# Attention: half-array score and value products, and the rests of two head groups transposed into one bank

**Profiler page.** One profiled execution on the slowest core, in us unless ns is written; L12 is line 12 of the kernel. 1 busy time (PEld: TensorE's weight loads), 2 busy tenths in 40 slices (PEclk: granted clock), 3 DMA queues, 4 the chain that ended last, 5 costly groups with the idle time before them and its releaser, 6 DMA issues.

```text
span 2396.4 us, 41386 instructions
## 1 busy us (share of the span) xinstructions
PE 2322.3 (97%) x16368; PEld 1897.3 (79%) x16368; DVE 1440.1 (60%) x1994; ACT 795.2 (33%) x1265; POOL 411.2 (17%) x401
## 2 busy tenths in 40 slices
PE   7999999999999999999999999788999999999999
PEld 6888877787788888888888788446888888888887
DVE  4444567776347656655765823873465576567655
ACT  5111235444233322332333422563243233323323
POOL 0000011121232111211111400432321111111110
PEclk9999989999999999999999999999999999999999
DMA  3231100002111121111111110001111111121113
GB/s 127 71 140 58 45 11 4 3 3 100 53 43 55 44 62 53 44 53 53 53 50 54 48 53 27 1 0 40 40 53 53 53 53 44 52 61 44 53 53 88
DMA packets 167185, 119.30 MB, mean 50 GB/s; under 512 B 3662, under 2 KB 164260, under 8 KB 166564
## 3 DMA queue, kind: packets, MB, share of 16 engines
q1 hardware_dynamic: 164284, 100.65, 14.2%
q0 software_dynamic: 2736, 17.04, 1.9%
q10 hardware_dynamic: 56, 0.01, 0.0%
HBM read 106.68 MB, written 10.49 MB: 49 GB/s over the span
## 4 chain that ended last, share of the span: by engine, by line
PE 93%; DVE 4%; issue 1%; ACT 1%; DMA 0%; SPq 0%; DVEq 0%; ACTq 0%
PE ps L280 35%; PE ps L404 25%; PE ps L397 15%; PE ps L1189 2%; PE ps L1211 1%; PE ps L1962 1%; PE ps L2314 1%; DVE probs L1991 1%; PE ps L296 1%; PE ps L351 1%; DVE softmax_stats L1996 1%; PE ps L1248 1%; PE ps L1931 1%; PE ps L1726 1%; PE ps L1387 1%
## 5 line engine op out<-in xcount | busy, mean ns | idle before, releaser
L235 ACT CAST w_hi<-w_raw 128x1024 fp32r<-128x1024 f32 x180 | 189.3, 1052 | 813.6 <-PE ps L280 594.1
L764 DVE TENSOR_TENSOR residual<-residual,ps 128x512 f32<-128x512 f32 x448 | 299.6, 686 | 159.6 <-PE ps L404 155.8
L280 PE MATMUL ps<-h_hi,w_hi 128*128 128x512 f32 x1232 | 383.1, 392 | 4.8 <-DVE h_lo L647 3.7
L280 PE MATMUL ps<-h_lo,w_hi 128*128 128x512 f32 x1232 | 379.9, 389 | 0.0
L280 PE MATMUL ps<-h_hi,w_lo 128*128 128x512 f32 x1232 | 379.3, 389 | 0.0
L280 PEld LDWEIGHTS ps<-h_hi,w_hi 128*128 128x128 f32 x1232 | 229.2, 188 | 52.9 <-issue 4.5
L280 PEld LDWEIGHTS ps<-h_hi,w_lo 128*128 128x128 f32 x1232 | 231.3, 188 | 48.6
L280 PEld LDWEIGHTS ps<-h_lo,w_hi 128*128 128x128 f32 x1232 | 231.3, 188 | 48.6
L239 DVE TENSOR_TENSOR w_lo<-w_raw,w_hi 128x1024 fp32r<-128x1024 f32 x180 | 224.6, 1248 | 26.8 <-ACT w_hi L235 26.8
L732 POOL TENSOR_TENSOR w_sums_raw<-w_raw 128x256 f32<-128x256 f32 x64 | 52.0, 813 | 1067.3 <-DMA w_raw<-in_mlp_down 647.6
L397 PE MATMUL ps<-h_hi,w_hi 128*128 128x512 f32 x512 | 199.2, 389 | 0.0
(11 more groups left out here) (389 smaller groups left out, 4012.9 us busy)
## 6 DMA issues: line engine op xcount, KB each, us to landing
w_raw<-in_mlp_up SPq DMA_DIRECT2D x64, 512.0 KB, 4.1
w_raw<-in_mlp_down SPq DMA_DIRECT2D x64, 512.0 KB, 3.4
w_raw<-in_w_in_ab SPq DMA_DIRECT2D x26, 512.0 KB, 3.8
w_raw<-in_w_qkv SPq DMA_DIRECT2D x10, 512.0 KB, 3.9
x_in_tile<-in_x POOLq DMA_DIRECT2D x8, 512.0 KB, 7.3
x_spill<-residual POOLq DMA_DIRECT2D x1, 4096.0 KB, 12.6
w_raw<-in_w_out_ab SPq DMA_DIRECT2D x8, 512.0 KB, 3.9
w_raw<-in_w_o SPq DMA_DIRECT2D x8, 512.0 KB, 3.9
```

The lines of the kernel that those rows point to most:

```text
L235: nc.scalar.copy(WH[:, slot], WR[:, slot]).then_inc(w_hi, 1)
L280: m = nc.tensor.matmul(acc(a_slot, half), ww, xx[:, k, half * HALF:(half + 1) * HALF], start=first, stop=last)
L764: dn_dve.done(TT(xk, xk, PS[:, bank_n, :], ALU.add), step)
```

**Starting point.**

- median of 3 runs: 2397.38 us (2395.8 to 2399.34)
- the profiled execution: 2398.16 us, span 2396.4 us
- TensorE, VectorE, ScalarE, GpSimd busy: 97%, 60%, 33%, 17% of the span
- chain that ended last: TensorE 93%, VectorE 4%, issue 1%, ScalarE 1%
- granted clock, mean: 0.992 of full speed
- attention, from the last score group of the first tile to the output projection: about 1503.5 to 1639.6 us

**Reference program.**

```python
D_MODEL, SEQ, CHUNK, WINDOW = 1024, 1024, 64, 128
N_HEADS, N_KV_HEADS, HEAD_DIM = 16, 2, 64

def swa_sink_mixer(h, w_qkv, q_gain, k_gain, sinks, w_o):
    ...  # q (16 heads), k, v (2 heads) from h @ w_qkv; q and k RMS-normed
    k_band = jnp.concatenate([shift_chunks(k, d) for d in offsets], axis=2)
    v_band = jnp.concatenate([shift_chunks(v, d) for d in offsets], axis=2)
    scores = jnp.einsum("bcqkgd,bcskd->bckgqs", q, k_band) * (HEAD_DIM ** -0.5)
    ...  # bias = -slope * distance, NEG_INF outside own and previous chunk
    scores = jnp.where(valid[None, :, None, None, None, :], scores + bias, NEG_INF)
    m = jnp.maximum(jnp.max(scores, axis=-1, keepdims=True), sink)
    p = jnp.exp(scores - m)
    denom = jnp.sum(p, axis=-1, keepdims=True) + jnp.exp(sink - m)
    o = jnp.einsum("bckgqs,bcskd->bcqkgd", p / denom, v_band)
    return o.reshape(bsz, s, N_HEADS * HEAD_DIM).astype(h.dtype) @ w_o
```

**Modification.**

- The key lies in both row halves, without zeros. Each head's score is a product over 64 rows and 192 columns; the two heads of a pair use different row halves and different banks.
- The rests of an even and an odd group share bank 5: the even group's last 128 columns are transposed whole, the rest landing in rows 64 to 127; the odd group's 64 columns are transposed into rows 0 to 63. ScalarE copies the bank once per pair of groups (VectorE did it once per group). The transposes of the probabilities use banks 4, 6, 7, 4 in place of bank 4 alone.
- The rest value products run over 64 rows, with the values of the rest in a tile of their own (`VREST`, transposed and copied once at the start). The output of the groups lies in banks 6 and 7 by group parity, and the output copies follow it.
- The attention loop is unrolled on TensorE alone.

```diff
@@ score products
             for j in two:
-                m = nc.tensor.matmul(score_banks(tile, g)[:, j].rearrange("p (a m) -> p a m", a=2), q[:, 2 * g + j],
-                                     K2[:, g // 2, :, bass.ds(tile * P, WIN)], start=True, stop=True)
-            sc_pe.done(m, f"sc{g}")
+                for par in two:
+                    rows = half_rows(par)
+                    m = nc.tensor.matmul(score_banks(tile, g)[:, par, WIN * j:WIN * j + WIN], q[rows, 2 * g + j],
+                                         K2[rows, g // 2, bass.ds(tile * P, WIN)], start=True, stop=True)
+                    if j:
+                        sc_pe.done(m, f"sc{g}{'ab'[par]}")
+
+        TA_BANK = (4, 6, 7, 4)
 
         def probs_transposes(t, tile, s, g):
             if g:
                 p_pool.wait(t, tile, f"p{g}")
             else:
-                pv_dve.wait(t, tile, f"p{g}")
-            if g > 0:
-                pv_act.wait(t, tile, f"e{g - 1}")
-                pv_dve.wait(t, tile, f"e{g - 1}")
+                pv_dve.wait(t, tile, "p0")
+            if g == 3:
+                pv_act.wait(t, tile, "e0")
+            elif at_start(tile, 1):
+                t.wait_ge(v_rest, 2)
+            else:
+                pv_act.wait(t, tile - 1, ("r1", "o0", "o1")[g])
+            if g == 2:
+                pv_act.wait(t, tile, "r0")
             for j in range(4):
-                m = nc.tensor.transpose(bank(4)[:, j], probs(tile, s, g)[:, j, 0:P], ident)
+                m = nc.tensor.transpose(bank(TA_BANK[g])[:, j], probs(tile, s, g)[:, j, 0:P], ident)
             pv_pe.done(m, f"ta{g}")
             for j in range(4):
-                m = nc.tensor.transpose(bank(5)[0:RH, j], probs(tile, s, g)[:, j, P:WIN], ident)
+                if g % 2 == 0:
+                    m = nc.tensor.transpose(bank(5)[:, j], probs(tile, s, g)[:, j, WIN - P:WIN], ident)
+                else:
+                    m = nc.tensor.transpose(bank(5)[0:RH, j], probs(tile, s, g)[:, j, P:WIN], ident)
             pv_pe.done(m, f"tb{g}")
@@ value products
-            for kv in range(NKV):
-                for n, pt in enumerate((PTA, PTB)):
-                    for par in two:
-                        o = PS[RH * par:RH * par + RH, 6 + kv].rearrange("p (a m) -> p a m", m=P)
-                        m = nc.tensor.matmul(o, VST[:, s, n, RH * kv:RH * kv + RH], pt[:, 8 * kv + par:8 * kv + 8:2],
-                                             start=n == 0, stop=n == 1)
-            pv_pe.done(m, "pv")
+            for g in range(4):
+                pv_act.wait(t, tile, ("e1", "e2", "e2", "r1")[g])
+                for par in two:
+                    nc.tensor.matmul(out_of(g, par), VST[:, s, 0, RH * (g // 2):RH * (g // 2) + RH],
+                                     PTA[:, 4 * g + par:4 * g + 4:2], start=g < 2, stop=False, skip_group_check=True)
+            for kv in range(NKV):
+                for par in two:
+                    for half in two:
+                        m = nc.tensor.matmul(out_of(2 * kv + half, par),
+                                             VST[half_rows(1 - half), s, 1, RH * kv:RH * kv + RH],
+                                             PTB[half_rows(1 - half), kv, par:4:2],
+                                             start=False, stop=True, skip_group_check=True)
+                        if kv:
+                            pv_pe.done(m, f"pv{2 * par + half}")
@@ VectorE: the four copies of the rests are gone
-                    else:
-                        rest_copy(dve, old, g - 1)
-                        if new is None and g == 3:
-                            split_lo(dve, 0, STAGE["wo"][0])
...
+                        if new is None:
+                            split_lo(dve, 0, STAGE["wo"][0])
...
-            if old is not None:
-                rest_copy(dve, old, 3)
@@ ScalarE
+            if at_start(old, 1):
+                v_rest_act(act)
             for g in range(4):
...
-                    pv_act.done(nc.scalar.copy(PTA[:, 4 * g:4 * g + 4], bank(4)), f"e{g}")
+                    pv_act.done(nc.scalar.copy(PTA[:, 4 * g:4 * g + 4], bank(TA_BANK[g])), f"e{g}")
+                    if g % 2:
+                        pv_pe.wait(act, old, f"tb{g}")
+                        pv_act.done(nc.scalar.copy(PTB[:, g // 2], bank(5)), f"r{g // 2}")
@@ values, once at the start
-            for n in range(9):
-                m = nc.tensor.transpose(bank((6, 7, 5)[n // 4])[:, n % 4], VP[:, P * n:P * n + P], ident)
+            for n in range(NT):
+                m = nc.tensor.transpose(bank(6 + n // 4)[:, n % 4], VP[:, P * n:P * n + P], ident)
+            m.then_inc(v_tr, 1)
+            for n in range(NT):
+                nc.tensor.transpose(bank(4 + n // 4)[:, n % 4], VP[:, P * n + RH:P * n + P + RH], ident)
+            for n in range(NT):
+                m = nc.tensor.transpose(bank(4 + n // 4)[0:RH, n % 4], VP[:, P * n + P:P * n + P + RH], ident)
             m.then_inc(v_tr, 1)
@@ TensorE's program
-            attention(t, round_pe)
+            attention_unrolled(t, round_pe)
```

More of the change, by code:

```diff
@@ L160, in hybrid_trunk @@
     Q = at("q_then_o", [KD, S], 120)
-    K2 = at("k_zero_padded", [NKV, 2, S + RH], 152)
+    K2 = at("k_both_halves", [NKV, S + RH], 152)
     VP = at("v_padded", [S + 2 * RH], 169.5)
@@ L166, in hybrid_trunk @@
     VST = at("v_window", [2, 2, P], 43)
-    VTOK = at("v_token_major", [9, P], 190.5)
+    VTOK = at("v_token_major", [NT, P], 190.5)
+    VREST = at("v_rest_twice", [NT, P], 198.5)
     PP = at("probs", [2, NQ, WIN], 50)
     PTA = at("probs_t_a", [NQ, P], 74)
-    PTB = at("probs_t_b", [NQ, P], 82)
+    PTB = at("probs_t_b", [NKV, 4, P], 82)
     STA = at("softmax_stats", [2, 6, NQ], 195.25)
@@ L1820, in qkv_dve @@
                 rows = slice(RH * kv, RH * kv + RH)
-                m = nc.vector.scalar_tensor_tensor(K2[rows, kv, kv, RH:RH + S], STB[0][rows], VT[rows, V_KG:V_KG + 1],
+                m = nc.vector.scalar_tensor_tensor(K2[rows, kv, RH:RH + S], STB[0][rows], VT[rows, V_KG:V_KG + 1],
                                                    acc_banks67[rows], ALU.mult, ALU.mult)
@@ L1853, in v_tokens_dve, with v_rest_act @@
             dve.wait_ge(v_tr, 1)
-            for n in (0, 1, 2):
-                rows = 4 if n < 2 else 1
-                nc.vector.tensor_copy(VTOK[:, 4 * n:4 * n + rows], bank((6, 7, 5)[n])[:, 0:rows]).then_inc(v_tok, 1)
+            for n in two:
+                nc.vector.tensor_copy(VTOK[:, 4 * n:4 * n + 4], bank(6 + n)).then_inc(v_tok, 1)
+        v_rest = sem("v_rest_token_major")
+        def v_rest_act(act):
+            act.wait_ge(v_tr, 2)
+            for n in two:
+                nc.scalar.copy(VREST[:, 4 * n:4 * n + 4], bank(4 + n)).then_inc(v_rest, 1)
         q_pool = Track("q_tile_copied", ["q"])
-        v_pool = Track("v_tile_copied", ["v"])
+        v_pool = Track("v_tile_copied", ["own", "rest"])
         p_pool = Track("probs_pool", ["p1", "p2", "p3"])
-        sc_pe = Track("score_pe", [f"sc{g}" for g in range(4)])
-        pv_pe = Track("value_pe", [f"t{w}{g}" for g in range(4) for w in "ab"] + ["pv"])
+        sc_pe = Track("score_pe", [f"sc{g}{half}" for g in range(4) for half in "ab"])
+        pv_pe = Track("value_pe", [f"t{w}{g}" for g in range(4) for w in "ab"] + ["pv0", "pv1", "pv2", "pv3"])
         sc_dve = Track("score_dve", [f"{w}{g}" for g in range(4) for w in ("b", "max", "neg")] + ["sink"])
-        pv_dve = Track("value_dve", ["den", "rcp", "p0", "e0", "e1", "e2", "e3"])
+        pv_dve = Track("value_dve", ["den", "rcp", "p0"])
         sc_act = Track("score_act", [f"e{g}" for g in range(4)] + ["sink"])
-        pv_act = Track("value_act", [f"e{g}" for g in range(4)] + ["o0", "o1"])
-        ptb_zero, nsnk_ok = sem("probs_rest_zero"), sem("minus_sinks_ready")
+        pv_act = Track("value_act", ["e0", "e1", "r0", "e2", "e3", "r1", "o0", "o1"])
+        nsnk_ok = sem("minus_sinks_ready")
         slopes = [2.0 ** (-8.0 * (h + 1) / NQ) for h in range(NQ)]
@@ L1881, in q_tile @@
             if not at_start(tile, 2):
-                sc_pe.wait(pool, tile - 2, "sc3")
+                sc_pe.wait(pool, tile - 2, "sc3b")
                 waited(pool, "pool")
@@ L1895, in first_pool @@
             q_tile(pool, 1, 1)
-            q_pool.wait(pool, 1, "q")
-            nc.gpsimd.memset(PTB[RH:P], 0.0).then_inc(ptb_zero, 1)
-            pool.wait_ge(ptb_zero, 1)
         def v_tile(pool, tile, s):
             if not at_start(tile, 2):
-                pv_pe.wait(pool, tile - 2, "pv")
+                pv_pe.wait(pool, tile - 2, "pv3")
                 waited(pool, "pool")
-            v_pool.done(nc.gpsimd.tensor_copy(VST[:, s], VTOK[:, bass.ds(tile, 2), :]), "v")
+            for n, (v, step) in enumerate(((VTOK, "own"), (VREST, "rest"))):
+                v_pool.done(nc.gpsimd.tensor_copy(VST[:, s, n], v[:, bass.ds(tile, 1), :].rearrange("p a n -> p (a n)")),
+                            step)
```

(45 more changed lines are left out.)

**Effect.** The edit saved 1.1% of the run time.

| | before | after |
|---|---|---|
| median, runs side by side | 2398.36 us (2395.8 to 2407.29, 4 runs) | 2374.39 us (2370.96 to 2382.81, 4 runs) |
| ratio, 95% interval | | 0.9893 [0.9873, 0.9913] |
| the profiled execution | 2398.16 us, span 2396.4 | 2370.96 us, span 2369.2 |

The account below looks back on a forecast made before the run. The old 16.1 us round was taken as a loop of waits, the new one as ScalarE's loop. Six rounds 15.5 us, first round and earlier scores about 3, last about 4: about 22 us saved, 2375 us predicted (2368 to 2386).

Parts of the forecast that it names:

- the one loop that the forecast added up: Steady attention round: ScalarE's work, the wait for value products and the hand-over in sequence, 13.5 us in all.
- the parts of the sum: Attention savings: six steady rounds 15.5 us, first round and earlier scores about 3, last round about 4; about 22 us.
- The steady round: Attention, from one set of value products to the next: 13.5 us in place of 16.1, 2.6 us less a round.
- The scores among the dense products and the first round: Scores ahead of the steady attention rounds, and the first round: about 3 us saved, less a later start of ScalarE.
- ScalarE's later start: Start of attention: ScalarE first copies the rests of the values, a deduction of unstated size from the about 3 us.
- The last round: End of attention, without the alternation of transposes and copies: about 4 us saved.
- The new loop is therefore ScalarE: Steady round: 11.2 us of ScalarE work, about 2 us waiting for value products, 0.3 us hand-over; 13.5 us.
- The score group: TensorE's scores of one group in attention: about 0.8 us at 192 columns in place of 1.50 us.
- ScalarE as the owner of every copy: Rival in attention: ScalarE holds up transposes, scores and VectorE, over 1 us more a round, about 2406 us; no chance of its own.

**Why the prediction was right.**

The prediction was 2375 us (2368 to 2386); 2374.4 was measured, a ratio of 0.9893 [0.9873, 0.9913]. The main cause of the gain: the old attention round was a chain of waits, in which the last group's transposes stood behind VectorE's rest copy (and that behind VectorE's score work on the next tile), and all 3.65 us of value products behind the last copy. The change took the rest copies off VectorE and let three quarters of the own value products run ahead of the last copy. In the old kernel, with all its products as they were, the rest copies were moved to ScalarE and the products of the first key head no longer waited for the copies of the second: the round at full clock fell from 16.1 to 14.2 us (13.1 with the whole change), and the kernel took 0.993 of the time before [0.9904, 0.9955], two thirds of the gain by the middle of the interval. All 3.61 us of its value products still stood on the loop; what had gone were the waits for the copies. In the changed kernel, making all own value products wait for the last copy again, one wait and nothing else, lengthened the attention stretch by 16.2 us of the 23.2 that it had gained, in one execution and in part by a lower granted clock; by the whole time it took 0.9927 [0.9904, 0.9951] of the kernel before against 0.9893, about a third of the gain.

That the time came out so close is in part luck: the new round was not the one loop that the forecast added up, and the parts of the sum missed to both sides (16.5 us for 15.5, 2.1 for about 3, 5.3 for about 4).

Point by point:

- The steady round was put at 13.5 us: 11.2 of ScalarE's work, 2 of waiting for value products, 0.3 of hand-over. The trace has 13.1 us where the clock was full, with 11.05 us of ScalarE's work and 1.8 us of value products behind the last copy; two of the six took 14.0 and 13.8, the first at a granted clock of 0.88, the second at full clock. From the value products of the first tile to those of the seventh, six rounds took 80.0 us (before 96.5): 16.5 us less, predicted 15.5.
- The scores among the dense products and the first round were put at about 3 us, less ScalarE's later start. They gave 2.1: 0.7 and 1.4.
- The last round was put at about 4 us; from its predecessor's value products to the output projection it fell from 19.5 to 14.2 us, 5.3 less. With all transposes in one bank again the stretch was 1.8 us longer and a steady round stayed at 13.1.
- "The new loop is therefore ScalarE" was too simple. With the rest copies moved to VectorE the two rounds at full clock took 13.0 and 14.1 us: ScalarE, freed of 1 us, waited 0.2 to 0.7 us at a time for VectorE's maxima. And scores of full width in the changed kernel cost 0.5 to 1.0 us a round. The loops through ScalarE and through TensorE's scores and VectorE are level; the estimate by ScalarE's busy time came out right because of that.
- The score group was put at 0.8 us by layer 0's row-half products; it took 0.85 on the chain, against 1.29 for the full-width group among dense products, and 0.90 against 1.50 behind the value products.
- The forecast weighed, and set aside, that ScalarE as the owner of every copy would hold up the other engines until a round was over 1 us longer than before. No round was. But TensorE did wait for ScalarE's copy of a pair of rests, 1.8 to 2.6 us once a round; ScalarE was busy meanwhile, so the wait itself cost nothing, but in two of the six rounds the clock fell behind it, and one of the two took 14.0 us.

The clock was missing from the prediction. Row-half scores alone, in the old kernel (with TensorE's loop unrolled, as the change has it), gained nothing: ratio 1.0006 [0.9989, 1.0023], rounds of 17.0 us at a clock of 0.90. By themselves, in the old order of copies and waits, the shorter scores were worth nothing; in the new order they saved 0.5 to 1.0 us a round.

Still open: the unrolled loop, the half-row rest products and the pairing of two rests in one bank were not undone alone, and in the old kernel the move of the rest copies and the split wait of the value products were not tried apart. For the pairing the trace has an indication only: with four rest copies a round ScalarE was busy 12.12 us and the round took 14.2, with two 11.05 and 13.1.

**What to carry to other kernels.**

In a loop where no engine is full, follow one round of the chain and ask of each piece why it stands behind the one before it: a copy placed late in a busy engine's program, or one wait for the last of many results, was worth more here than halving the score products. Let the work on early parts of a result start when those parts are there. And before shortening products in such a loop, see what the engine will do with the time: if it only waits longer, the granted clock may fall and take the gain back.

**What the runs showed of the hardware.**

- Shorter products made a round longer: with row-half scores alone TensorE's wait grew from 0.97 to 2.09 us, and behind it four transposes and the next four started 0.88 us apart in place of 0.49, so that the round went from 16.1 to 17.0 us at a mean granted clock of 0.90. The length of a single wait does not tell whether the clock falls: in the changed kernel it fell after 1.77 and 2.07 us, and not after 1.85 and 2.56.
- In the changed kernel with full-width scores, a VectorE operation of 0.16 to 0.27 us took 0.91 to 1.00 us in the four rounds in which GpSimd copied a query tile (1.04 us) at the same time, and ended together with that copy. No run tested whether the copy is the reason.
- Half the size gave less than half the time. Sixteen records of 64 rows by 64 columns with 256 moving columns took 1.02 to 1.15 us, about 64 to 72 ns each; sixteen of 128 rows by 64 columns with as many moving columns took 1.88 us on the chain, about 117 ns each. So half the rows gave a factor of 1.6 to 1.8. The row-half scores gave 1.5 (1.29 to 0.85 us a group). The Trainium skill, "TensorEngine Tiling (Array Packing)", Theoretical Speedup, has up to 2 times where a dimension is at most 64; 1.5 to 1.8 times was measured here.
